# Split projections in the first layer and Horner's rule in the scan of a two-layer decoder step

**Trace summary.** One profiled execution on the slowest core, in us unless ns is written; L12 is line 12 of the kernel. 1 busy time (PEld: TensorE's weight loads), 2 busy tenths in 40 slices (PEclk: granted clock), 3 DMA queues, 4 the chain that ended last, 5 costly groups with the idle time before them and its releaser, 6 DMA issues. The chain is left out here.

```text
span 3554.3 us, 65646 instructions
## 1 busy us (share of the span) xinstructions
PE 3338.1 (94%) x28998; PEld 2794.8 (79%) x28998; DVE 1204.4 (34%) x2081; ACT 868.3 (24%) x1615; POOL 462.7 (13%) x375
## 2 busy tenths in 40 slices
PE   8998887989999999989999799998889899999997
PEld 5666454679999999955566699998445899999997
DVE  4766543241111212343445334343223411112114
ACT  2001334332111121201445233332321311111112
POOL 0000210011222122100011111111000122122221
PEclk9999899999999999999999899998689899999998
DMA  2123543011111111022133322231300111111112
GB/s 90 53 47 109 154 132 143 1 47 36 55 39 57 42 43 54 25 67 68 59 139 121 103 48 48 49 61 39 128 0 0 54 41 56 39 52 48 37 53 67
DMA packets 175983, 222.41 MB, mean 63 GB/s; under 512 B 104884, under 2 KB 126133, under 8 KB 174933
## 3 DMA queue, kind: packets, MB, share of 16 engines
q1 hardware_dynamic: 163268, 174.42, 16.8%
q0 software_dynamic: 12432, 43.80, 3.3%
HBM read 180.63 MB, written 37.55 MB: 61 GB/s over the span
## 5 line engine op out<-in xcount | busy, mean ns | idle before, releaser
L2663 PE MATMUL f_out<-f_u_hi,f_weights_hi 128*128 128x352 f32 x2112 | 686.8, 325 | 26.1 <-POOL f_weights_lo L2638 25.3
L2664 PE MATMUL f_out<-f_u_lo,f_weights_hi 128*128 128x352 f32 x2112 | 680.0, 322 | 0.0
L2665 PE MATMUL f_out<-f_u_hi,f_weights_lo 128*128 128x352 f32 x2112 | 679.4, 322 | 0.0
L2638 POOL TENSOR_TENSOR f_weights_lo<-f_weights,f_weights_hi 128x1024 fp32r<-128x1024 f32 (+2 forms) x168 | 323.8, 1928 | 1656.7 <-ACT f_weights_hi L2685 1656.7
L1469 PE MATMUL rf_out<-rf_mixed,rf_weights 128*128 128x352 f32 (+2 forms) x1344 | 411.5, 464 | 17.4 <-DVE rf_mixed L1645 17.4
L2663 PEld LDWEIGHTS f_out<-f_u_hi,f_weights_hi 128*128 128x128 f32 x2112 | 398.2, 189 | 31.8 <-POOL f_weights_lo L2638 27.0
L2664 PEld LDWEIGHTS f_out<-f_u_lo,f_weights_hi 128*128 128x128 f32 x2112 | 399.3, 189 | 0.0
L2665 PEld LDWEIGHTS f_out<-f_u_hi,f_weights_lo 128*128 128x128 f32 x2112 | 398.3, 189 | 0.0
L1469 PEld LDWEIGHTS rf_out<-rf_mixed,rf_weights 128*128 128x128 f32 (+2 forms) x1344 | 245.5, 185 | 178.4 <-issue 48.1
L2746 DVE TENSOR_TENSOR f_product<-f_out,f_gate 128x352 f32<-128x352 f32 x132 | 69.1, 525 | 860.5 <-PE f_out L2665 857.9
L2663 PE MATMUL f_out<-f_inner_hi,f_weights_hi 128*128 128x352 f32 x1056 | 341.4, 323 | 4.0 <-DVE f_inner_lo L2757 4.0
(11 more groups left out here) (352 smaller groups left out, 4399.3 us busy)
## 6 DMA issues: line engine op xcount, KB each, us to landing
f_weights<-in_w_gu SPq DMA_DIRECT2D x88, 512.0 KB, 3.7
f_weights<-in_w_down SPq DMA_DIRECT2D x48, 256.0 KB, 2.6
rf_weights<-in_w_rkv SPq DMA_DIRECT2D x24, 512.0 KB, 4.4
f_weights<-in_w_down SPq DMA_DIRECT2D x32, 320.0 KB, 2.9
all_hT<-in_cache_k SPq DMA_DIRECT2D x32, 256.0 KB, 4.9
all_hT<-in_cache_k POOLq DMA_DIRECT2D x32, 256.0 KB, 4.3
all_hT<-in_cache_v SPq DMA_DIRECT2D x32, 256.0 KB, 3.8
all_hT<-in_cache_v POOLq DMA_DIRECT2D x32, 256.0 KB, 4.0
```

The lines of the kernel that those rows point to most:

```text
L2638: pool.tensor_tensor(lo[:, s, :w], raw[:, s, :w], hi[:, s, :w].bitcast(F32), ALU.subtract).then_inc(lo_ready, 1)
L2663: pe.matmul(out, hi[:, s, w], x_hi, start=(k == 0), stop=False)
L2664: pe.matmul(out, hi[:, s, w], x_lo, start=False, stop=False)
L2665: last = pe.matmul(out, lo[:, s, w], x_hi, start=False, stop=(k == parts - 1))
```

**Starting point.**

| | us |
|---|---|
| time before, median of 3 | 3551.99 |
| profiled execution, its time / span | 3555.99 / 3554.3 |
| TensorE busy / VectorE / ScalarE / GpSimd | 3338.1 / 1204.4 / 868.3 / 462.7 |
| mean granted TensorE clock | 0.962 of full speed |
| TensorE's wait for the first query weights | 4.8 |
| eight 128 x 128 transposes in attention, together | 1.09 (0.13 to 0.14 each) |
| gated projection, then queries, keys and values, by the timeline | to about 134, to about 341 |
| scan over the prompt's chunks | about 1990 to 2450 |

**Computes.**

```python
# 1024 prompt tokens and 8 x 4 sample tokens (T = 1056), D = 1024, all float32
u = rmsnorm(h, norm_mix)
z = u @ w_in_ab                                  # 1024 x 2560
q, k, v, gv, gg = split(z, [512, 1024, 1536, 2048])
q, k = rope_partial(q), rope_partial(k)          # 4 heads, two maps of 64 each
o = attend(q, k, v, lam)                         # prompt: causal; sample: paged cache + new rows
glu = gv * sigmoid(gg)                           # 512 channels
c = silu(layernorm(depthwise_conv31(glu) + b))
h = h + concat([rmsnorm(o), c]) @ w_out_ab
h = h + swiglu(rmsnorm(h))
# second layer: RWKV-7, a scan over tokens for 16 heads of 64
S = S * d_t + (S a_t) b_t' + v_t k_t'            # y_t = S r_t
h = h + mix ; h = h + swiglu(rmsnorm(h)) ; y = rmsnorm(h)
```

**Modification.** The high and low halves of the normalized input (uh, ul) and of each weight tile (wh, wl) are made once; every gated, query, key and value product becomes three float32r products. ScalarE makes the high halves, GpSimd the weights' low halves, VectorE the input's. The values are made by channel like queries and keys, and then turned to tokens by transposes. Buffers move to make room: the input's tile holds the trigonometric tables and the raw weights during this stage, the sample's convolution is written into the gated tile's free end and no longer waits for the values, and the cache's pages load later. In the scan, (I + D)(I + D^2)(I + D^4)(I + D^8) becomes Y + D^4(Y + D^4(Y + D^4 Y)) with Y = (I + D)(I + D^2), and the turning of k_end moves behind the second of these steps.

```diff
-EARLY_FIRST, EARLY_BETWEEN = 13, 3
+EARLY_FIRST, EARLY_BETWEEN = 10, 3
...
 def load_norm_glu(...):
+                for i in range(GLU_JOBS + 1):                      # gpsimd
...
+                    pool.tensor_tensor(wl[:, i % 2], raw_of(i), wh[:, i % 2].bitcast(F32), ALU.subtract).then_inc(lo_ready, 1)
...
+                    for k in range(KD):                            # tensor: project(i, n)
+                        if i == 0:
+                            pe.wait_ge(u_lo, n * KD + k + 1)
+                        w = slice(k * P, (k + 1) * P)
+                        pe.matmul(out, wh[:, s, w], uh[:, k, chunk(n)], start=(k == 0), stop=False)
+                        pe.matmul(out, wh[:, s, w], ul[:, k, chunk(n)], start=False, stop=False)
+                        last = pe.matmul(out, wl[:, s, w], uh[:, k, chunk(n)], start=False, stop=(k == KD - 1))
...
+                for n in range(NCH):
+                    for i in range(2):
+                        project(i, n)
...
+                        act.activation(uh[:, k, chunk(n)], u[:, j % 2], ACT.Copy).then_inc(u_hi, 1)
...
+                    dve.tensor_tensor(ul[:, k, chunk(n)], u[:, j % 2], uh[:, k, chunk(n)].bitcast(F32),
+                                      ALU.subtract).then_inc(u_lo, 1)
...
 def queries_keys_values(...):
+                for n in range(RING):                              # sync, and gpsimd with pages 2, 3
+                    if n == 2:
+                        sp.wait_ge(lo_ready, QKV_JOBS - 1)
+                    if n == 3:
+                        sp.wait_ge(v_done, V_TURNS)
                     for j in (0, 1):
                         load_page(sp, n, j, ring, table, pages_in, A)
-                sp.wait_ge(v_taken, 2 * V_BLOCKS)
+                sp.wait_ge(v_taken, V_TURNS)
                 sp.dma_start(O["v"][:, :TP // P], V[:, :TP // P]).then_inc(stored, 16)
...
+                def by_token(h):
+                    pe.wait_ge(vT_ready, (h + 1) * NCH)
+                    for g, (lo, hi) in enumerate(V_GROUPS):        # blocks 0-3, 4-7, 8
...
+                        for b in range(lo, hi):
+                            at = partner[x % 2][:, (b - lo) * P:(b - lo + 1) * P]
+                            if b < TP // P:
+                                last = pe.transpose(at, vT[:, b * P:(b + 1) * P], K.ident)
...
+                        if 0 <= j < QK_STEPS:
+                            turn(j)
+                        if i > 2 * AH and n == 0:
+                            by_token(i - 2 * AH - 1)
...
-                dve.wait_ge(v_done, 2 * V_BLOCKS)
                 for c in range(BT):
                     sample_conv(c)
...
 def prompt_chunks(...):
-IN_PRODUCTS = ("PA", "Q", "KA", "VB", "kT", "D2", "X1", "D4", "X2", "D8", "X3", "FT", "X", "Z1", "Z2", "Z3")
+IN_PRODUCTS = ("PA", "Q", "KA", "VB", "D2", "X1", "D4", "H1", "H2", "kT", "H3", "FT", "X", "Z1", "Z2", "Z3")
...
-                            by_head(pe, B.wide(c, "D4")[:, p, :CL], B.D2[:, p, CL:], B.D2[:, p, :CL], True, True)
-                            last = by_head(pe, B.wide(c, "D4")[:, p, CL:], B.D2[:, p, :CL], B.D2[:, p, CL:], True, True)
+                            last = by_head(pe, B.half(c, "D4")[:, p], B.D2[:, p, CL:], B.D2[:, p, :CL], True, True)
...
+                def fourths(c, name):
+                    for B in groups:
+                        if name == "H1":
+                            pe.wait_ge(B.by_act, in_act(c, "D4"))
+                        pe.wait_ge(B.by_dve, in_dve(c, {"H1": "X1", "H2": "H1", "H3": "H2"}[name]))
+                        bank_free(B, c, name)
+                        right = B.XT if name == "H1" else B.H
                         for p in range(GP):
-                            last = by_head(pe, B.half(c, "X2")[:, p], B.D4[:, p, :CL], B.XT[:, p], True, True)
+                            last = by_head(pe, B.half(c, name)[:, p], B.D4[:, p], right[:, p], True, True)
                         last.then_inc(B.products, 1)
...
                     solve(c)
-                    second_factor(c + 1)
+                    fourths(c + 1, "H1")
                     state_update(c)
-                    third_factor(c + 1)
+                    fourths(c + 1, "H2")
+                    keys_by_token(c + 1)
+                    fourths(c + 1, "H3")
                     outputs(c)
                     off_blocks(c + 1)
```

More of the change, by code:

```diff
@@ L8 @@
 F32 = mybir.dt.float32
+F32R = mybir.dt.float32r
 ALU = mybir.AluOpType
@@ L286, in conv_tap, with load_norm_glu @@
         dve.scalar_tensor_tensor(dst, src, w, acc[:], ALU.mult, ALU.add).then_inc(tap, 1)
[L289 to L295, removed]
+GLU_JOBS = 2 * BT
+QKV_JOBS = 3 * AH
+def load_norm_glu(nc, hT, rstd, cst, vec, K, uh, ul, wh, wl, ahead, glu, acc, room_a, room_b, A):
+    with Stage(nc, "gl") as st:
+        sq = room_a[:, :2 * T].rearrange("p (s t) -> p s t", s=2)
+        raw = room_a[:, 2 * T:2 * T + 2 * KD * P].rearrange("p (s c) -> p s c", s=2)
+        u = room_b[:, :2 * TC].rearrange("p (s c) -> p s c", s=2)
+        gate = room_b[:, T:2 * T].rearrange("p (n c) -> p n c", n=NCH)
+        banks = [st.bank(f"out{i}") for i in range(2 * NCH)]
+        loaded = [st.sem(f"weights_loaded{s}") for s in range(2)]
         x_in = [st.sem(f"x_loaded{k}") for k in range(KD)]
@@ L298, in load_norm_glu, with done, raw_of @@
         squared, summed, logged, rooted, normed = (st.sem(n) for n in ("squared", "summed", "logged", "rooted", "normed"))
+        u_hi, u_lo, hi_ready, lo_ready = (st.sem(n) for n in ("u_hi", "u_lo", "weights_hi_ready", "weights_lo_ready"))
         gate_ready, product_done, tap = st.sem("gate_ready"), st.sem("product_done"), st.sem("tap")
-        chunk_done, sums = st.chunk_done, st.banks[NCH:]
+        chunk_done, sums = st.sem("chunk_done"), banks[NCH:]
         gain = vec[:, VEC.at["mix"]][:, :KD]
+        def done(i, n):
+            return 2 * n + i + 1 if i < 2 else i * NCH + n + 1
+        def raw_of(i):
+            return raw[:, i % 2] if i < GLU_JOBS else ahead
         with nc.Block() as block:
@@ L308, in _ @@
                 sp.dma_start(vec[:], A["vec"]).then_inc(vec_in, 16)
-                for i in range(2 * BT):
+                for i in range(GLU_JOBS + 1):
                     if i >= 2:
-                        sp.wait_ge(chunk_done, (i - 1) * NCH)
-                    sp.dma_start(st.slots[:, i % 2], A["w_glu"][i]).then_inc(st.loaded[i % 2], 16)
+                        sp.wait_ge(lo_ready, i - 1)
+                    if i == GLU_JOBS:
+                        sp.wait_ge(normed, NCH * KD)
+                    sp.dma_start(raw_of(i), A["w_glu"][i] if i < GLU_JOBS else A["w_qkv"][0]).then_inc(loaded[i % 2], 16)
             @block.gpsimd
@@ L316, in _, with project @@
                 pool.memset(glu[:, :, 0:LEAD], 0.0).then_inc(lead_zeroed, 1)
+                for i in range(GLU_JOBS + 1):
+                    if i >= 2:
+                        pool.wait_ge(chunk_done, done(i - 2, NCH - 1))
+                    pool.wait_ge(hi_ready, i + 1)
+                    pool.tensor_tensor(wl[:, i % 2], raw_of(i), wh[:, i % 2].bitcast(F32), ALU.subtract).then_inc(lo_ready, 1)
             @block.tensor
             def _(pe):
+                def project(i, n):
+                    s, t = i % 2, i // 2
+                    if n == 0:
+                        pe.wait_ge(lo_ready, i + 1)
+                    if i == 1:
+                        pe.wait_ge(logged, n + 1)
+                    if t:
+                        pe.wait_ge(product_done if s else gate_ready, (t - 1) * NCH + n + 1)
+                    out = banks[s * NCH + n][:, :TC]
+                    for k in range(KD):
[5 more added lines that the diff above has]
+                        last = pe.matmul(out, wl[:, s, w], uh[:, k, chunk(n)], start=False, stop=(k == KD - 1))
+                    last.then_inc(chunk_done, 1)
                 pe.wait_ge(cst_in, 16)
@@ L325, in _, with split_hi @@
                     last.then_inc(summed, 1)
-                for i in range(2 * BT):
-                    s, t = i % 2, i // 2
-                    pe.wait_ge(st.loaded[s], 16 * (t + 1))
+                for n in range(NCH):
+                    for i in range(2):
+                        project(i, n)
+                for i in range(2, GLU_JOBS):
                     for n in range(NCH):
[L330 to L339, removed]
+                        project(i, n)
             @block.scalar
             def _(act):
+                def split_hi(i):
+                    act.wait_ge(loaded[i % 2], 16 * (i // 2 + 1))
+                    if i >= 2:
+                        act.wait_ge(chunk_done, done(i - 2, NCH - 1))
+                    act.activation(wh[:, i % 2], raw_of(i), ACT.Copy).then_inc(hi_ready, 1)
                 for k in range(KD):
@@ L354, in _ @@
                     act.activation(rstd[:, chunk(n)], rstd[:, chunk(n)], ACT.Exp, scale=-0.5).then_inc(rooted, 1)
[L355 to L360, removed]
```

(176 more changed lines are left out.)

156 lines of the change are left out of this document (65 added, 91 removed).

**Effect.** The kernel now needs 1.5% less time.

The changed kernel takes 3501.39 us (median of 4 runs, 3498.79 to 3505.58) where the kernel before takes 3555.12 us (4 runs), a ratio of 0.9851 with a 95% interval of 0.9833 to 0.9870: 53.7 us faster. Executions of one and the same kernel differ as well (the kernel before took 3544.1 to 3558.9 us in all its runs): a few us in a stage that the change does not touch can be such a difference.

A forecast was written before the change was run, and what follows sets the result against it. TensorE was taken to bound the projections and scan. Terms of -15, -20, -8, -4, +2 and -16 us, less 4 for VectorE and 3 for the chain, gave about -54 us: 3497 us, range 3475 to 3525.

The forecast's parts named there:

- Price of a split product: Projections: a split product of three instructions takes 0.476 us against 0.583 us for a plain one, saving 0.107 us.
- Queries, keys and values: Projections before attention: queries and keys -20 us, values -8 us, stretch without products before attention +2 us.
- Gated stage: Gated projection: six of eight jobs, 144 products, gain, -15 us; the wait between the projections mostly goes, -4 us.
- VectorE's thin margin: Gated and query stages: VectorE just keeps up, 22.1 us against 22.9 per pair of gated jobs; 4 us taken off the gain.
- The strongest way to be slower: Projections: GpSimd's subtractions slow VectorE's taps by a third, 53 us; about 3565 us with scan's chain exposed; any slowing 0.04.
- Scan: Scan, TensorE-bound: Horner's rule removes 32 instructions from each of 16 chunks, -16 us; 3 us may be lost to the longer chain.

**Why the prediction was right in its sum and not in its parts.**

The main cause is settled: the projections and the scan were bound by TensorE, and the change gives TensorE less to do. 3497 us was forecast, 3501.4 us measured (3555.1 before). The sum was right in part by luck, since the gated stage's miss was made up for elsewhere. With the split projections alone the kernel took 3514.3 us, 40.6 us less than before; with Horner's rule alone 3539.2 us, 11.5 us less than before.

- **Price of a split product (right).** The feed-forward layers' rows gave 0.475 us for three passes (300 us by 631; the forecast wrote 0.476) against 0.583 us for a plain float32 product. In the gated stage after the change three passes took 0.471 us (191 instructions in 30 us).
- **Queries, keys and values (right).** -20, -8 and +2 us, 26 in all, were forecast from the first query product to the first attention scores; the stage went from 204.1 to 177.3 us, -26.8. The parts came out too: queries and keys went from 129.8 to 109.0 us, the values with the wait behind them from 74.3 to 68.3. That wait grew from 11.24 to 13.57 us: late cache pages now stand ahead of the values' store, which is issued 2.3 us after the last copy of the values and takes 10.0 us to land, 6.3 before.
- **Gated stage (the step that failed).** The forecast for the stage up to the first query product took 15 us off the products and 4 off the wait before the queries, and set 4 us against them for VectorE's thin margin of 22.1 against 22.9 us in a pair of jobs: 15 in all. The stage gained 6.6 us. What failed is this term of 4 us: the margin was worked out from VectorE's durations with GpSimd idle. GpSimd's weight subtractions, 2.4 to 3.4 us each, hold up VectorE's operations on two SBUF operands, the taps above all: a tap went from 1284 to 1493 ns on average, VectorE ended the stage 9 us behind TensorE, and the old wait for weights was replaced by one of 8.9 us for VectorE. With 18 of the 20 subtractions cut to 8 columns the taps fell to 1283 ns and the queries started at 132.0 us instead of 142.1. So the term for VectorE should have been 12 us (10.1 in the gated stage, 1.9 behind it), not 4; the first two subtractions, left whole in that run, are not counted in it. In that run's profile attention and the stages behind it took 7.4 of the 12 us back, and by the medians the kernel was 6.4 us shorter. The change had also cut VectorE's taps in this stage from 57 to 48; with 57 the queries started at 153.0 us and the kernel took 3511.0 us, 9.6 more.

The price stood in the trace of the kernel before, in the feed-forward layers, where GpSimd already made such subtractions:

```profile
737.50 4.96 POOL L2638 TENSOR_TENSOR f_weights_lo<-f_weights,f_weights_hi 128x1024 fp32r<-128x1024 f32 x2 [185.74 <-ACT f_weights_hi L2685]
```

```profile
737.83 2.40 DVE L2723 TENSOR_TENSOR f_u_lo<-f_u,f_u_hi 128x352 fp32r<-128x352 f32 x1 [1.70 <-ACT f_u_hi L2691]
740.27 2.58 DVE L2731 SCALAR_TENSOR_TENSOR f_u<-all_hT,all_vectors,all_rstd 128x352 f32<-128x352 f32 x1
742.76 0.51 DVE L2723 TENSOR_TENSOR f_u_lo<-f_u,f_u_hi 128x352 fp32r<-128x352 f32 x1
743.31 0.58 DVE L2731 SCALAR_TENSOR_TENSOR f_u<-all_hT,all_vectors,all_rstd 128x352 f32<-128x352 f32 x1
```

Beside two subtractions, two VectorE operations on two SBUF operands took 2.40 and 2.58 us there, and 0.51 and 0.58 us once these were over.

- **The strongest way to be slower (right mechanism, half the size).** It said that GpSimd would slow the taps by a third, 53 us. The forecast held it for unlikely (0.04 for any way to be slower), but the mechanism was at work in every kernel with the full subtractions. The taps slowed by 16%; all VectorE work of the two stages grew by 31.7 us. Only 12.0 of these were on the path: from the first query product to attention TensorE set the pace, and the stage fell by only 1.9 us when VectorE had 20.2 us less to do in it.
- **Scan (right).** -16 us from 32 instructions less in each of 16 chunks, with 3 us held back for the longer chain. The scan went from 455.7 to 438.7 us; with Horner's rule alone to 439.6. The chain costs nothing that can be seen: TensorE's time without work was 6.8 us with the rule alone, 7.3 before. But the stage behind it, the sample's scan, whose code is unchanged, took 124.2 to 125.7 us in the four profiled kernels with the rule and 121.9 and 122.1 in the two without, at a mean granted clock of 0.61 to 0.62 against 0.64, which gave 2 to 4 us back. That was not in the forecast, and why the clock is lower there stays open.
- **Attention (missed, and it hid the miss above).** No change was forecast; 387.1 us became 380.4 in the profiled execution, with the same work, at a mean granted clock of 0.95 against 0.93. The sum came within 5 us partly because this gain stood in for the 8.4 us that the gated stage fell short of its forecast, together with 4 us more in the scan (the 3 held back were not needed) and 2.9 in the last stage. That is luck. In the six profiled kernels attention's time goes with the clock: TensorE's time without work in it is 59.5 to 60.3 us in all of them, and only the time of its products differs. No run says what moves the clock, and executions of one kernel also differ, by 6.8 us for the changed one.

The Trainium skill has the rule that decided the gated stage, on the page "SBUF — State Buffer", section "Who interferes with whom": a VectorE instruction with two SBUF inputs contends with a GpSimd instruction that reads SBUF, and one with at most one SBUF input does not, outside VectorE's two-port modes. The trace agrees: beside a subtraction of 2.56 us an operation on two SBUF operands took 2.11 us instead of 0.53, while one with a PSUM operand kept its 0.52 us.

**What to carry to other kernels.**

When a change moves work to an engine that was idle, ask what that engine shares with the one that is nearly full: VectorE's budget of 22.1 us against TensorE's 22.9 looked safe by durations from a stage in which GpSimd did nothing, while a later stage of the same trace had the price in it. Look for operations with two SBUF operands on VectorE before giving GpSimd a large SBUF operation beside them, and leave about 1.8 us of VectorE time for each 1024-column subtraction (31.7 us for 18 here). Check a sum that comes out right stage by stage: here one stage's missing 8 us and another's unexplained 7 nearly cancelled.

**What the runs showed of the hardware that was not expected.**

- A float32 subtraction of 128 x 1024 on GpSimd took 2.39 us at least in the query stage, and up to 3.17 us where a VectorE tap was under way as it began; VectorE's taps beside one took up to 3.50 us instead of 1.28. VectorE's operations with a PSUM operand never took more than 0.53 us (24 of the rotary's multiplications, 12 gated products; three of either ran beside a subtraction).
- The same attention instructions took 380.3 to 387.1 us in six profiled executions, in step with the mean granted TensorE clock: 387.1 and 385.0 us at 0.93, 384.1 and 381.6 at 0.94, 380.4 and 380.3 at 0.95. TensorE works in bursts there, and the clock is at either of its two levels, 2.4 and 1.2 GHz: in the kernel before it was 0.50 of full speed from 350 to 360 us, with TensorE without work from 341.5 to 352.8, and 0.98 from 360 to 365 us. Between kernels that do not touch this stage its time differed by up to 6.8 us; whether that comes with what stands ahead of it or by chance was not settled.
